# Grouped-query values with V stationary on column halves, outputs transposed and divided at the PSUM read, modulation chunks four rounds later

**Trace summary.** How to read it: one execution, slowest core, us unless ns; L and a number is a source line. 1 busy time by engine, 2 the same in 40 slices (tenths; PEclk the granted TensorE clock), 3 DMA queues, 4 the chain that set the end, 5 groups by cost and what they waited for, 6 DMA issues and landing times.

```text
span 2376.2 us, 35462 instructions
## 1 busy us (share of the span) xinstructions
PE 1986.7 (84%) x13669; PEld 1104.0 (46%) x13669; DVE 667.5 (28%) x1683; ACT 464.0 (20%) x1139; POOL 317.0 (13%) x457
## 2 busy tenths in 40 slices
PE   4879998887957998989992899999975999999991
PEld 3456666765434333333331667777643333333330
DVE  2134466653763000000005411211364000000005
ACT  1012234432000111111114322332200111111111
POOL 0000002200001222122111200010001222221211
PEclk9989999998977999999995899999986999999996
DMA  9576600024043999999985111230423999999983
GB/s 275 186 214 231 213 11 18 1 87 165 27 164 118 408 422 419 418 420 417 414 357 164 36 31 31 58 108 4 185 94 132 398 418 419 419 416 411 412 367 109
DMA packets 155698, 546.36 MB, mean 230 GB/s; under 512 B 26097, under 2 KB 65065, under 8 KB 137825
## 3 DMA queue, kind: packets, MB, share of 16 engines
q1 hardware_dynamic: 135392, 494.29, 53.4%
q0 software_dynamic: 14352, 26.89, 3.3%
q10 hardware_dynamic: 5872, 24.07, 2.9%
HBM read 537.99 MB, written 32.49 MB: 240 GB/s over the span
## 4 chain that ended last, share of the span: by engine, by line
PE 55%; DMA 31%; DVE 9%; issue 3%; ACT 1%; SPq 1%; POOL 1%; DVEq 0%; ACTq 0%; POOLq 0%
DMA BIG<-in_w 23%; PE PB L780 12%; PE PB L718 6%; DMA ROWS<-in_w_mod 5%; PE PB L529 4%; PE PB L679 4%; PE PB L579 3%; PE PB L803 3%; PE PB L668 3%; PE PB L640 2%; PE PB L671 2%; PE PB L788 2%; PE PB L481 2%; PE PB L554 2%; PE PB L569 2%
## 5 line engine op out<-in xcount | busy, mean ns | idle before, releaser
L780 PE MATMUL PB<-BIG,HT 128*64 128x512 f32 x2048 | 459.1, 601 | 44.0 <-DMA BIG<-in_w 44.0
L780 PEld LDWEIGHTS PB<-BIG,HT 128*64 128x64 f32 x2048 | 143.5, 138 | 318.8 <-issue 266.1
L803 PE MATMUL PB<-BIG,HT 128*64 128x512 f32 x1024 | 233.8, 598 | 27.2 <-DVE HT L1783 25.8
L529 PE MATMUL PB<-BIG,HT 128*128 128x384 f32 (+1 forms) x768 | 201.6, 413 | 5.0 <-ACT BIG L1022 3.3
L1777 DVE TENSOR_TENSOR HT<-HT,PB 128x256 f32<-128x256 f32 x64 | 27.0, 421 | 524.4 <-ACT HT L1131 524.4
L529 PEld LDWEIGHTS PB<-BIG,HT 128*128 128x128 f32 x768 | 125.5, 193 | 64.7 <-issue 4.8
L803 PEld LDWEIGHTS PB<-BIG,HT 128*64 128x64 f32 x1024 | 73.9, 136 | 151.6 <-issue 147.6
L718 PE MATMUL PB<-BIG,HT 128*128 128x512 f32 x320 | 141.9, 602 | 0.0
L788 PE MATMUL PB<-BIG,HT 128*32 128x256 f32 x2176 | 124.5, 381 | 0.0
L1131 ACT ACTIVATE HT<-PB 128x256 f32<-128x256 f32 x64 | 24.6, 384 | 461.5 <-PE PB L780 461.5
L1567 DVE CUSTOM_DVE_ANT_0 BIG<-PB,BIG 128x512 f32<-128x512 f32 x64 | 44.3, 692 | 248.3 <-PE PB L618 247.0
(11 more groups left out here) (230 smaller groups left out, 2353.3 us busy)
## 6 DMA issues: line engine op xcount, KB each, us to landing
BIG<-in_w SPq DMA_DIRECT2D x192, 2048.0 KB, 19.3
ROWS<-in_w_mod SPq DMA_DIRECT2D x20, 2048.0 KB, 8.3
BIG<-in_w_in_odd SPq DMA_DIRECT2D x24, 512.0 KB, 5.6
OO<-expert_rows ACTq DMA_DIRECT2D x10, 1024.0 KB, 5.0
BIG<-in_w_mod SPq DMA_DIRECT2D x4, 2048.0 KB, 18.7
BIG<-in_w_in_even SPq DMA_DIRECT2D x12, 512.0 KB, 8.0
ROWS<-mod_rows SPq DMA_DIRECT2D x12, 512.0 KB, 7.4
h_rows<-OO ACTq DMA_DIRECT2D x10, 512.0 KB, 2.6
```

The source lines that it names most:

```text
L529: last = mm(PB[:, 6 + g % 2, 0:width], HT[:, k, P * t:P * (t + 1)], w[:, k, 0:width], start=k == 0, stop=k == KT - 1)
L780: last = mm(PB[CA * h:CA * (h + 1), 2 * u, :], XTA[u][:, at:at + CA], W13[u][:, :, k, 256 * h:256 * (h + 1)], start=k == 0, stop=k == KT - 1)
L803: last = mm(PB[CA * h:CA * (h + 1), 6, :], HTA[u][:, at:at + CA], W2[u][:, f, 512 * h:512 * (h + 1)], start=f == 0, stop=f == 3)
```

**Timings so far.**

| | us |
|---|---|
| median of 3 runs | 2376.78 |
| lowest, highest | 2374.37, 2378.11 |
| the profiled execution | 2378.01 |
| its span, first to last instruction | 2376.2 |
| TensorE busy | 1986.7 (84%) |
| VectorE, ScalarE, GpSimd busy | 667.5, 464.0, 317.0 |
| mean granted TensorE clock | 0.939 |

**Computes.**

```python
def diff_attn_core(q, k, v, lam, lam_init, sub_g):
    b, nq = q.shape[:2]
    s = jnp.einsum('bqhmd,bkhmd->bhmqk', q, k) * (HEAD_DIM ** -0.5)
    p = softmax_f32(s)
    a = (p[:, :, 0] - lam * p[:, :, 1]).astype(v.dtype)
    o = jnp.einsum('bhqk,bkhe->bqhe', a, v)
    o = rms_norm(o, sub_g) * (1.0 - lam_init)
    return o.reshape(b, nq, A_V)

def gqa_core(q, k, v):
    b, nq = q.shape[:2]
    q = q.reshape(b, nq, B_KV_HEADS, B_HEADS // B_KV_HEADS, HEAD_DIM)
    s = jnp.einsum('bqgrd,bkgd->bgrqk', q, k) * (HEAD_DIM ** -0.5)
    p = softmax_f32(s).astype(v.dtype)
    o = jnp.einsum('bgrqk,bkgd->bqgrd', p, v)
    return o.reshape(b, nq, B_Q)
```

**Modification.** The diff below is cut to what matters. Ahead of it, in words:

- MOD_AT goes from 2 to 6: chunks ride on projections 6 to 25. The three weight transfers of stages 2, 3 and 4 are issued singly, behind chunks 1, 2, 3, then 7, 8, 9, then 13, 14, 15.
- For B, `values_T` makes V stationary (64 columns of one key-value head) and lets the transposed probabilities move. Head 0 goes to PSUM partitions 0 to 63, head 1 to 64 to 127, alternating, so the outputs of both are transposed: head dimension on partitions, query on columns.
- The division by the sum then runs along columns. VectorE builds two diagonal matrices of reciprocals (`factors`, DIAG); TensorE multiplies ones by them, which spreads each reciprocal over 64 partitions; ScalarE copies that to FAC; VectorE multiplies by it when it reads the result from PSUM (`outs_T`).
- Products lie in banks 6 and 7, so `trans` waits for the PTE copies only, and `project` is no longer split. Round 50 gets a wait for `mod_ready`.
- A's norm: ScalarE scales the heads (`scale_heads`), GpSimd only takes the root; the gain `sub_g` is applied where `stage_c` copies the transposed tile. B's half of OO needs no transpose there; the rows of WO for it are loaded in matching order, in six transfers instead of two.

```diff
+        DIAG = BIG[:, 24064:24576].rearrange("p (u m n) -> p u m n", u=2, m=2)
+        FAC = BIG[:, 22784:23040].rearrange("p (u n) -> p u n", u=2)
+        ones64 = CO[:, C_ONE:C_ONE + 1].to_broadcast([P, HD])
...
-        MOD_AT = 2
+        MOD_AT = NT
...
+                    at = slice(512 * n, 512 * (n + 1))
+                    if l:
+                        sp.dma_start(WO[n], src[:, :, at]).then_inc(S("wo_loaded"), 16)
+                    else:
+                        sp.dma_start(WO[n][:, 0:4, :], src[:, 0:4, at]).then_inc(S("wo_loaded"), 16)
+                        for h in range(2):
+                            rows = A["w_out_even"][0][512 + 256 * h:768 + 256 * h, at].rearrange("(k p) n -> p k n", p=HD)
+                            sp.dma_start(WO[n][HD * h:HD * (h + 1), 4:8, :], rows).then_inc(S("wo_loaded"), 16)
...
+            for n in range(NLATE):
+                late(n, n + 1)
+                if n % NT in (1, 2, 3):
+                    stage_weights(n // NT + 2, n % NT - 1)
...
+                def factors(n, bank):
+
+                    pe.wait_ge(S("diag"), n - NUA + 1)
+                    for m in range(2):
+                        last = mm(PB[HD * m:HD * (m + 1), bank, 3 * P:4 * P], ones64, DIAG[:, n % 2, m, :], start=True, stop=True)
+                    last.then_inc(S("fac"), 1)
+
...
+                def values_T(n, bank):
+
+                    t = unit(n)[1]
+                    c = part(n, 1)
                     pe.wait_ge(S("att_pt_a"), c + 1)
                     pe.wait_ge(S("att_pt_d"), c + 1)
+                    pe.wait_ge(S("fac_out"), n - NUA + 1)
                     nj = n_keys(t) // P
                     for j in range(nj):
-                        last = mm(PB[:, 4, 3 * P:4 * P], PTE[:, c % 2, j, :], values_of(st)[:, j, :], start=j == 0, stop=j == nj - 1)
+                        for m in range(2):
+                            own = slice(HD * m, HD * (m + 1))
+                            last = mm(PB[own, bank, 2 * P:3 * P], BV[:, j, own], PTE[:, m, j, :], start=j == 0, stop=j == nj - 1)
                     last.then_inc(S("att_o"), 1)
 
...
+                    trans(n, 0)
+                    if n + 1 < NUNIT:
+                        scores(n + 1)
+                    if n > NUA:
+                        pe.wait_ge(S("att_o_out"), n)
+                    if g < NPROJ + 2:
                         rotated_T(g - 2)
-                    if n >= 0:
-                        trans(n, 0)
-                    if 0 <= n + 1 < NUNIT:
-                        scores(n + 1)
-                    if n >= 0:
-                        values(n, 0)
-                    if g < NPROJ:
-                        project(g, range(4 if n >= NUA else KT))
                     if g == NPROJ + 2:
                         pe.wait_ge(S("qk_out"), NPROJ)
                         pe.wait_ge(S("mod_added"), 12 + FIRST)
                         mod_columns(1, 6)
-                    if n >= NUA:
-                        trans(n, 1)
-                        if g < NPROJ:
-                            project(g, range(4, KT))
-                        values(n, 1)
-                pe.wait_ge(S("att_o_out"), LAST_T)
+                        pe.wait_ge(S("mod_ready"), 2)
+                    if g <= NPROJ:
+                        pe.wait_ge(S("pj_out"), g)
+                    factors(n, 6 + (g + 1) % 2)
+                    trans(n, 1)
+                    if g < NPROJ:
+                        project(g)
+                    values_T(n, 6 + (g + 1) % 2)
+                pe.wait_ge(S("att_o_out"), NUNIT)
 
...
-                            last = mm(PB[:, 2 * (n % 2) + h, 0:512], HT[:, k, P * t:P * (t + 1)], WO[h][:, k, :],
+                            o = HT[:, k, P * t:P * (t + 1)] if l or k < 4 else OO[:, t, P * k:P * (k + 1)]
+                            last = mm(PB[:, 2 * (n % 2) + h, 0:512], o, WO[h][:, k, :],
                                       start=k == 0, stop=k == KT - 1)
...
+                def scale_heads(t):
+                    act.wait_ge(S("sub_root"), t + 1)
+                    for h in range(4):
+                        last = fn(OO[:, t, P * h:P * (h + 1)], OO[:, t, P * h:P * (h + 1)], ACT.Copy, scale=SUBMS[:, 1, h:h + 1])
+                    last.then_inc(S("o_normed"), 1)
...
-                    if 2 <= g < NPROJ + 2:
+                    if n < NUA and g >= 2:
                         give(g - 2)
                     if n >= 0:
                         transposed(n, 0)
+                    if n >= NUA and g < NPROJ + 2:
+                        give(g - 2)
+                    if n >= NUA:
+                        factors(n, 6 + (g + 1) % 2)
+                        transposed(n, 1)
                     if 0 <= n + 1 < NUNIT:
                         exps(n + 1, 0)
                         exps(n + 1, 1)
-                    if n >= NUA:
-                        transposed(n, 1)
+                    if NUA < n - 1 <= NUA + NT:
+                        scale_heads(n - 2 - NUA)
...
-                o = OO[:, t, 0:512].rearrange("p (h n) -> p h n", h=4)
                 po.wait_ge(S("squared"), t + 1)
-                nc.gpsimd.tensor_scalar(SUBMS[:, 1, :], SUBMS[:, 0, :], 1.0 / P, EPS, ALU.mult, ALU.add).then_inc(S("sub_steps"), 1)
-                po.wait_ge(S("sub_steps"), 3 * t + 1)
-                tt(SUBMS[:, 1, :], SUBMS[:, 1, :], MHALF[:, 0:4], ALU.pow).then_inc(S("sub_steps"), 1)
-                po.wait_ge(S("sub_steps"), 3 * t + 2)
-                tt(o, o, SUBMS[:, 1, :].unsqueeze(2).to_broadcast([P, 4, P]), ALU.mult).then_inc(S("sub_steps"), 1)
-                po.wait_ge(S("sub_steps"), 3 * t + 3)
-                tt(o, o, SUBG[:, :].unsqueeze(1).to_broadcast([P, 4, P]), ALU.mult).then_inc(S("o_normed"), 1)
+                nc.gpsimd.tensor_scalar(SUBMS[:, 1, :], SUBMS[:, 0, :], 1.0 / P, EPS, ALU.mult, ALU.add).then_inc(S("sub_ms"), 1)
+                po.wait_ge(S("sub_ms"), t + 1)
+                tt(SUBMS[:, 1, :], SUBMS[:, 1, :], MHALF[:, 0:4], ALU.pow).then_inc(S("sub_root"), 1)
...
+                def factors(n):
+                    ve.wait_ge(S("att_exp"), 2 * n + 2)
+                    if n >= 4:
+                        ve.wait_ge(S("att_o_out"), n - 3)
+                    st.then(v.reciprocal(RCP[:, n % 4, 0:2], SUM[:, n % 4, 0:2]))
+                    v.tensor_tensor(DIAG[:, n % 2, :, :], ident.unsqueeze(1).to_broadcast([P, 2, P]),
+                                    RCP[:, n % 4, 0:2].unsqueeze(2).to_broadcast([P, 2, P]), ALU.mult).then_inc(S("diag"), 1)
+
+                def outs_T(n, bank):
+                    st_, t = unit(n)
+                    ve.wait_ge(S("att_o"), n + 1)
+                    v.tensor_tensor(OO[:, t, P * st_:P * (st_ + 1)], PB[:, bank, 2 * P:3 * P], FAC[:, n % 2, :], ALU.mult
                                     ).then_inc(S("att_o_out"), 1)
 
...
+                    if n > NUA:
+                        outs_T(n - 1, 6 + g % 2)
+                    transposed(n, 0)
+                    factors(n)
+                    if g <= NPROJ:
+                        squared(g - 1)
+                    if n + 1 < NUNIT:
                         maxima(n + 1, 0)
                         maxima(n + 1, 1)
-                    if n >= 0:
-                        outs(n, 0)
-                    if 1 <= g <= NPROJ:
-                        if n < NUA:
-                            turn(g - 1)
-                        turned(g - 1)
                     if g == NPROJ + 2:
                         next_columns()
-                    if 0 <= n + 1 < NUA:
-                        weigh(n + 1)
-                    if n >= NUA:
-                        transposed(n, 1)
-                outs(NUNIT - 1, 1)
+                    transposed(n, 1)
+                    if g <= NPROJ:
+                        turn(g - 1)
+                        turned(g - 1)
```

170 lines of the change are left out of this document (99 added, 71 removed).

**After the run.** The edit saved 2.7% of the run time.

The changed kernel takes 2311.25 us (median of 4 runs, 2308.62 to 2312.82) where the kernel before takes 2377.32 beside it (4 runs, 2374.37 to 2378.11): ratio 0.9727, 95% interval 0.9710 to 0.9744, 66.1 us less. The forecast was 2311.6. The total is right; several terms of its sum are not, and they cancel.

What follows compares the result with a forecast made beforehand. Transfers bound rounds 2 to 7, TensorE and its handovers rounds 32 to 55. Savings 29.9 - 9.2 - 2 + 27.6 + 14.7 + 4.2 = 65.2 us off 2378.0 gave 2312.8, adjusted to 2311.6; range 2298 to 2328.

Steps and rivals of the forecast that it cites:

- Term 1: Modulation chunks four rounds later: 29.9 us saved in rounds 2 to 7, 9.2 lost in 22 to 25, 2 lost overall.
- the stall of round 7: Round 7's chunk, asked for during GpSimd's position-bias copy, makes TensorE wait 2.5 us, between 0 and 9.
- The lost cover of rounds 22 to 25: Rounds 22 to 25 now carry chunks beside attention work: 9.2 us lost.
- The thirds: Weights of stages 2 to 4 go out in thirds behind nine chunks, sharing queues: 2 us lost in all.
- The rival in which chunks and thirds collide: All 18 loads starting in rounds 7 to 24 are late by 0.5 us more: 9 us, 2320; chance 0.08.
- Term 2, with a projection: Grouped-query rounds 32 to 47: values on alternating column halves and no wait for the division; 99.5 us, 27.6 saved.
- Term 2, the last 8 rounds: Rounds 48 to 55, bound by VectorE's chain: 44.4 us plus 4 for the clock, 48.4; 14.7 saved.
- Does another engine take over?: Rounds 32 to 47: VectorE needs 5.1 us of a 6.2 us mean round; it and ScalarE have room.
- Term 3: Head of the output stage: tiles are transposed at 4 of 8 column blocks; 4.2 us saved.
- Halves not side by side: Grouped-query values: column halves do not run in parallel, 27 us lost, 2339; chance 0.08.
- VectorE's chain in every unit: Each grouped-query unit waits on VectorE as in the last 8 rounds, 14 us in all: 2325; chance 0.15.
- The clock: TensorE's granted clock falls, as it did before in the gappy rounds after 47; chance 0.07.

Runs made afterwards that it cites:

- the late copy: Changed kernel with GpSimd's copy of the position biases moved from behind projection 5 to behind projection 25: 2302.35 us, ratio 0.9683.
- the values alone: Changed kernel with chunks back on projections 2 to 21 and weight loads in bursts as before: 2326.59 us, ratio 0.9793.

**Why the prediction came out as it did.**

**What bounds it, and the reading.** Three stretches with three limits was the right picture, and nearly all of the saving lies in them. 2.5 us more came in rounds 26 to 31, where the sum had nothing.

**Term 1 failed at the stall of round 7.** "I take a stall of 2.5 us, between 0 (the copy alone drains faster) and 9 (it holds the transfer to its full 17.6)". It was 8.18, near the upper end: by 108.0 us, when the copy was all but done, at most 0.07 of the chunk's 2 MB had moved; the 64 records behind the stall then cost 1.7 more, since they ran at a granted clock of 0.50; for that the sum had no term. 5.7 + 1.7 = 7.4 is a little more than the 6.8 missed in rounds 2 to 7. The earlier trace rows together were a warning: before, the chunk took 21.88 us beside a copy of 17.6, where a chunk alone takes about 8 (7.84 and 7.88 above). The slow records stood in the same trace, in round 6:

```profile
131.52 3.64 PE L481 MATMUL PB<-ROWS 128*32 128x128 f32 x64 [13.40 <-DMA ROWS<-in_w_mod]
```

The sign that was named for this ("L481 waiting under 4 us in all") did not come. The run with the late copy shows the cause.

**The lost cover of rounds 22 to 25** was 9.5 against 9.2. **The thirds** cost nothing that these traces show: rounds 8 to 21 take 151.14 us in both, 151.04 with the values alone and 149.6 to 151.1 in the other runs with thirds beside the new values, and the 2 us were taken without need. The rival in which chunks and thirds collide had 9 us for the same thing; the whole of rounds 8 to 21 speaks against it.

**Term 2, with a projection.** Long rounds 6.98 (forecast 7.0), long with short 6.57 (6.3), short with long 5.23 (5.2). The middle one is the miss of 2.3 us: the five rounds of that kind took 33.8 where the sum had 31.5. In three of them TensorE waits 0.38 or 0.39 us for DIAG in place of 0.1; round 32 waits 0.76 for it and 0.37 for the rotation and takes 7.36; round 38 waits 0.55 for ScalarE (L1058) and takes 6.76. The stretch saved 25.3, and 2.5 more came in rounds 26 to 31: the 1.70 us of the bracket in the earlier trace rows, a wait for the rotation at the end of round 31, is gone, as round 32 now begins with the first transposes and scores. The forecast's count began behind that wait. Together it is 27.8 against 27.6, and that agreement is luck: the sum was 2.3 too high where it counted and had nothing for the 2.5. The value records (0.061) and the handover (0.43) are borne out by the rows and by the two runs that take each away.

**Term 2, the last 8 rounds.** 5.54, 4.74, 8.47, 4.90, 6.32, 6.31, 5.55, 3.97 against 5.6, 4.8, 7.4, 4.8, 6.5, 6.5, 5.3, 3.5, and 45.8 in all against 48.4. The chain was named rightly. The allowance of 4 us for the clock was too much: it fell around round 50 alone (0.69 in 478 to 483, 0.96 on the whole), and cost there about 1.3 us of values and 0.2 of transposes. That gaps lower the clock, on which the 4 us rested, is not shown: 12.2 us of idle time (45.80 less 33.62) stood in these rounds.

**Does another engine take over?** No copy of VectorE is awaited in rounds 32 to 47. From 360 to 511 us L611 waits 3.1 us on L1574 in all, and these are three rows of the last 8 rounds (1.22, 1.48, 0.43); the 4.7 put down to L1084 are five more of them, and in the two long ones of 1.31 it was VectorE's copy again, as shown for round 52:

```profile
L611 PE MATMUL PB<-BIG 128*64 128x128 f32 x448 | 31.1, 285 | 7.8 <-ACT BIG L1084 4.7 <-DVE BIG L1574 3.1
```

ScalarE did get in the way once: in round 38 its scaled copies (1.27 us) and squares ran on, and TensorE waited 0.55 us for its copy of a projection. The prediction had said that the time to the second transposes covers this.

**Term 3** gave 2.75 where 2.2 was forecast before the first mix, and the first matmul of the experts is 66.7 us earlier, so 3.0 more up to there, against 2.0. The rest of the 69.5 by which the spans differ comes after layer 1's mix (67.4 there) and from the 2.4 us before round 2. The change touches neither: round 2 begins between 62.97 and 67.58 us in the eleven experiments, at 65.22 in the one that keeps the chunks where they were. That is why the span overstates it.

**The rivals.** Halves not side by side: no, and the run without alternation prices that at 12.6 us, not 27, since short units lose nothing and its 0.100 us a record lies below the 0.111 that the rival used (the whole array's is 0.107 by the earlier trace rows). VectorE's chain in every unit: no, only in the last 8. The clock: 1.00 in rounds 32 to 47. None of them would have ended near 2311.

**The pitch on halves.** At half of the whole array's 0.107 us a record the 24 value records would take 1.28 us from their start to the next transposes, and they take 1.47; the four records of `factors` take 0.37 where 0.21 would do. That is 0.19 and 0.16 us a unit above half the pitch, 24 x 0.35 = 8.4 us in all. The forecast's 0.061 us a record and its 0.25 for the factors hold most of it; what takes this time, no run isolated.

**So the forecast hit by cancellation.** -9.4 us of misses met +9.5, of which 2.4 is a start of the run that has nothing to do with the change.
